# Where a decode kernel keeps gathered keys and values: paired pages, or a region for each

### What does this kernel compute?

```python
def selected_attention(q, kv_sel, valid_sel, kv_own, valid_own):
    s_sel = jnp.einsum('btgrd,btgsd->btgrs', q, kv_sel[..., 0, :])
    ...
    p = masked_softmax(s, valid).astype(kv_sel.dtype)
    ...
    return (jnp.einsum('btgrs,btgsd->btgrd', p[..., :n_sel], kv_sel[..., 1, :])
            + jnp.einsum('btgrs,bsgd->btgrd', p[..., n_sel:], kv_own[..., 1, :]))

def window_attention(q, kv, q_pos, k_pos):
    s = jnp.einsum('...tgrd,...sgd->...tgrs', q, kv[..., 0, :]).astype(jnp.float32) * ATT_SCALE
    ...
    return jnp.einsum('...tgrs,...sgd->...tgrd', p.astype(kv.dtype), kv[..., 1, :])

def merge_and_ffn(x, conv_out, att_out, ...):
    mix = jnp.concatenate([rmsnorm(conv_out, ...), rmsnorm(att_out, ...)], axis=-1) @ w_out
    x = x + mix
    ...
```

### What does the change do?

The first half's keys and values lie in two regions of on-chip memory (`sel_k`, `sel_v`) rather than side by side for each page; the window rows are laid out in DRAM and on the chip by key or value, pair of batch entries and page, and so are kept in one run per partition for each of the two. What later takes their places (`w_out`, the rows of `x`, the second half's window keys and values) is contiguous per partition. The pages of the first half are loaded in the order 0 to 3, all behind the wait for `conv_kept`, and each goes to two places.

```diff
-        win_pages = flat(AQ, 4096).rearrange("p (s n) -> p s n", n=256)
+        sel_both = flat(A1, 16384).rearrange("p (v s n) -> p s v n", v=2, n=P)
+        sel_k, sel_v = sel_both[:, :, 0], sel_both[:, :, 1]
+        win_both = flat(AQ, 4096)
+        win_rows = win_both.rearrange("p (r j m) -> p r j m", r=4, j=4)
         earlier = flat(A4 + TILES * 512, 512).rearrange("p (i j) -> p i j", i=16)
 
         def load_window(sp, pages_of, event):
 
-            sp.dma_start(win_pages.rearrange("p (b j) n -> p b j n", j=4)[:, :, pages_of],
-                         a["state_win_use"][0:16].rearrange("(b j) p n -> p b j n", j=4)[:, :, pages_of])\
+            sp.dma_start(win_rows[:, :, pages_of],
+                         a["state_win_use"][0].rearrange("p (r j m) -> p r j m", r=4, j=4)[:, :, pages_of])\
               .then_inc(sem(event), 16)
+
+        def window_page(b, j, v):
+
+            return win_rows[:, 2 * v + b // 2, j, P * (b % 2):P * (b % 2) + P]
...
-                    load_pages(sp, a["cache_sel"], page_places(sp, a["cache_sel"], b * PAGES),
-                               lambda q: pages[:, PAGES * b + q, :], f"sel_page{b}")
+                    places = page_places(sp, a["cache_sel"], b * PAGES)
+                    for q in range(PAGES):
+                        sp.dma_start(sel_both[:, PAGES * b + q], a["cache_sel"][bass.ds(places[q], 1)]
+                                     .rearrange("a p (v n) -> (a p) v n", v=2)).then_inc(sem(f"sel_page{b}"), 16)
...
-                first_half(2)
-                first_half(3)
                 places = page_places(sp, a["cache_sel"], HALF + 2 * PAGES)
                 load_pages(sp, a["cache_sel"], places, lambda q: early_keys(2, q), "sel_keys2", slice(0, P))
                 sp.wait_ge(sem("conv_kept"), 32)
-                first_half(0)
-                first_half(1)
+                for b in range(4):
+                    first_half(b)
...
-            return pages[:, PAGES * b + 4 * c:PAGES * b + 4 * c + 4, 0:P]
+            return sel_k[:, PAGES * b + 4 * c:PAGES * b + 4 * c + 4]
...
-                return pages[:, PAGES * b + j, 0:P]
-            return pages[:, PAGES * b + j, P:2 * P]
+                return sel_k[:, PAGES * b + j]
+            return sel_v[:, PAGES * b + j]
...
-        w_out_to = [pages[:, 0:32, P:2 * P], pages[:, 32:48, 0:P], flat(A1 + 16384, 2048).rearrange("p (s n) -> p s n", n=P)]
-        mixT = pages[:, 0:16, 0:P].rearrange("p (s k) n -> p s k n", s=2)
-        hT = pages[:, 16:32, 0:P].rearrange("p (s k) n -> p s k n", s=2)
-        xt = pages[:, 32:48, P:2 * P].rearrange("p (s j) n -> p s j n", s=2)
+        w_out_to = [sel_v[:, 0:32], sel_k[:, 32:48], flat(A1 + 16384, 2048).rearrange("p (s n) -> p s n", n=P)]
+        mixT = sel_k[:, 0:16].rearrange("p (s k) n -> p s k n", s=2)
+        hT = sel_k[:, 16:32].rearrange("p (s k) n -> p s k n", s=2)
+        xt = flat(A1 + 8192 + 32 * P, 2048).rearrange("p (s n) -> p s n", s=2)
...
-                    sp.dma_start(w_out_to[part], a["w_out"][512 * (part > 0):512 * (part > 0) + 512]
-                                 .rearrange("(p c) (s m) -> p c s m", c=4, m=P)[:, first:first + n]
-                                 .rearrange("p c s m -> p (c s) m")).then_inc(sem(f"w_out_in{part}"), 16)
+                    sp.dma_start(w_out_to[part].rearrange("p (c s) m -> p c (s m)", c=n),
+                                 a["w_out"][512 * (part > 0):512 * (part > 0) + 512]
+                                 .rearrange("(p c) n -> p c n", c=4)[:, first:first + n])\
+                      .then_inc(sem(f"w_out_in{part}"), 16)
 
                 def load_x(t):
-                    sp.dma_start(xt[:rows(t), t % 2], x_rows[t].rearrange("p (j n) -> p j n", n=P))\
+                    sp.dma_start(xt[:rows(t), t % 2], x_rows[t])\
...
-                sp.dma_start(win_pages[:, :, 0:P], a["state_win_use"][16:32, :, 0:P].rearrange("s p n -> p s n"))\
+                sp.dma_start(win_both[:, 0:2048], a["state_win_use"][1, :, 0:2048])\
...
-                sp.dma_start(win_pages[:, :, P:2 * P], a["state_win_use"][16:32, :, P:2 * P].rearrange("s p n -> p s n"))\
+                sp.dma_start(win_both[:, 2048:4096], a["state_win_use"][1, :, 2048:4096])\
...
-                    dve.tensor_tensor(x_res[:n, t, o:o + 512].rearrange("p (j n) -> p j n", n=P),
-                                      ps[:n, 2 + half, :].rearrange("p (j n) -> p j n", n=P),
-                                      xt[:n, t % 2, 4 * half:4 * half + 4], ALU.add).then_inc(sem(f"merged{half}"), 1)
+                    dve.tensor_tensor(x_res[:n, t, o:o + 512], ps[:n, 2 + half, :], xt[:n, t % 2, o:o + 512], ALU.add).then_inc(sem(f"merged{half}"), 1)
...
-    d["state_win_use"] = by_use(d["state_win"])
+    d["state_win_use"] = by_use(d["state_win"]).reshape(2, 2, 2, 4, P, 2, P)\
+        .transpose(0, 4, 5, 1, 3, 2, 6).reshape(2, P, 4096)
```

More of the change, by code:

```diff
@@ L1390, in _ @@
                 sp.wait_ge(sem("s_scored"), 4)
-                load_pages(sp, a["cache_sel"], late_places["sp", 0], lambda q: pages[:, q, 0:P], "sel_values0",
+                load_pages(sp, a["cache_sel"], late_places["sp", 0], lambda q: sel_k[:, q], "sel_values0",
                            slice(P, 2 * P))
                 sp.wait_ge(sem("s_win_scored"), 1)
-                sp.dma_start(win_pages[:, :, 0:P], a["state_win_use"][16:32, :, 0:P].rearrange("s p n -> p s n"))\
+                sp.dma_start(win_both[:, 0:2048], a["state_win_use"][1, :, 0:2048])\
                   .then_inc(sem("win_keys"), 16)
@@ L1428, in _ @@
                 for b in (1, 3):
-                    load_pages(pool, a["cache_sel"], late_places["pool", b], lambda q: pages[:, PAGES * b + q, 0:P],
+                    load_pages(pool, a["cache_sel"], late_places["pool", b], lambda q: sel_k[:, PAGES * b + q],
                                f"sel_values{b}", slice(P, 2 * P))
@@ L1466, in win_scores @@
                         pe.wait_ge(sem("win_last"), 16)
-                    by_batch(half, WIN_BANK[half], 0, 512, lambda b: win_pages[:, 4 * b:4 * b + 4, 0:P])\
+                    by_batch(half, WIN_BANK[half], 0, 512, lambda b: win_rows[:, b // 2, :, P * (b % 2):P * (b % 2) + P])\
                         .then_inc(sem("s_win_scored"), 1)
@@ L1524, in sel_values @@
                     values(half, 0, terms + [(spT[:32, OWN_SEL], lambda b: v_new[:32, 0, :])])
-                    terms = [(spT[:, PAGES + j], lambda b, j=j: win_pages[:, 4 * b + j, P:2 * P]) for j in range(4)]
+                    terms = [(spT[:, PAGES + j], lambda b, j=j: window_page(b, j, 1)) for j in range(4)]
                     values(half, P, terms + [(spT[:32, OWN_WIN], lambda b: v_new[:32, 1, :])])
@@ L1876, in merge_last @@
                     dve.wait_ge(sem(f"xt_in{NQ % 2}"), 16 * (NQ // 2 + 1))
-                    merged = x_res[:n, NQ, :].rearrange("p (j n) -> p j n", n=P)
-                    dve.tensor_tensor(merged, merged, xt[:n, NQ % 2], ALU.add)\
+                    dve.tensor_tensor(x_res[:n, NQ, :], x_res[:n, NQ, :], xt[:n, NQ % 2], ALU.add)\
                        .then_inc(sem("merged1"), 1)
```

### What did one profiled run look like?

How to read it: one execution, slowest core, us unless ns; L and a number is a source line. 1 busy time by engine, 2 the same in 40 slices (tenths; PEclk the granted TensorE clock), 3 DMA queues, 4 the chain that set the end, 5 groups by cost and what they waited for, 6 DMA issues and landing times. The chain is left out here.

```text
span 1569.0 us, 22334 instructions
## 1 busy us (share of the span) xinstructions
PE 1394.6 (89%) x7470; PEld 821.5 (52%) x7470; DVE 685.8 (44%) x1413; ACT 370.6 (24%) x802; POOL 211.5 (13%) x363
## 2 busy tenths in 40 slices
PE   5999999889889898886999759999999999999950
PEld 3665544489655666555555434455444455444420
DVE  3398688671488777766245450011010011111027
ACT  4000011142366555552111101111111111111112
POOL 0000122153230000024000010111111111111101
PEclk9999999989689999998999869999999999999985
DMA  8500111174443000019311078999999999999935
GB/s 294 214 40 1 41 54 60 55 261 156 148 148 92 28 2 15 1 51 288 118 54 54 34 286 326 397 409 407 416 414 403 417 389 401 403 404 396 404 131 227
DMA packets 99400, 330.94 MB, mean 211 GB/s; under 512 B 12391, under 2 KB 58856, under 8 KB 76467
## 3 DMA queue, kind: packets, MB, share of 16 engines
q1 hardware_dynamic: 83626, 292.88, 48.0%
q0 software_dynamic: 15696, 37.09, 6.8%
HBM read 313.11 MB, written 31.62 MB: 220 GB/s over the span
## 5 line engine op out<-in xcount | busy, mean ns | idle before, releaser
L2118 PE MATMUL ps<-arena 128*128 128x512 f32 x544 | 238.2, 596 | 0.1
L2118 PEld LDWEIGHTS ps<-arena 128*128 128x128 f32 x544 | 102.2, 190 | 135.5 <-issue 135.5
L569 DVE SCALAR_TENSOR_TENSOR arena<-arena 128x1024 f32<-128x1024 f32 x120 | 151.4, 1312 | 1.2
L402 PE MATMUL ps<-arena 128*128 128x512 f32 (+1 forms) x384 | 141.2, 528 | 0.0
L2127 PE MATMUL ps<-arena 128*64 128x256 f32 x1088 | 121.2, 381 | 0.0
L356 PE MATMUL ps<-arena 128*128 128x352 f32 x384 | 115.9, 464 | 4.5 <-issue 4.1
L2171 PE MATMUL ps<-arena 128*128 128x512 f32 x272 | 119.5, 592 | 0.0
L1186 ACT ACTIVATE arena<-ps,arena 128x640 f32<-128x640 f32 (+7 forms) x128 | 89.7, 701 | 108.5 <-DVE arena L1262 103.6
L1584 PE MATMUL ps<-arena 128*128 128x512 f32 x256 | 114.6, 602 | 0.4 <-ACT arena L1693 0.4
L2231 DVE TENSOR_TENSOR arena<-arena,ps 128x512 f32<-128x512 f32 x17 | 11.7, 688 | 225.0 <-PE ps L2118 225.0
L402 PEld LDWEIGHTS ps<-arena 128*128 128x128 f32 x384 | 72.5, 190 | 66.7 <-issue 61.2
(11 more groups left out here) (367 smaller groups left out, 1588.2 us busy)
## 6 DMA issues: line engine op xcount, KB each, us to landing
arena<-in_w_gate SPq DMA_DIRECT2D x34, 2048.0 KB, 8.6
arena<-in_w_up SPq DMA_DIRECT2D x34, 2048.0 KB, 14.5
arena<-in_w_down SPq DMA_DIRECT2D x34, 2048.0 KB
arena<-in_cache_cmp SPq DMA_DIRECT2D x80, 128.0 KB, 2.6
arena<-in_x_prompt SPq DMA_DIRECT2D x16, 512.0 KB, 5.7
arena<-in_cache_sel SPq DMA_DIRECT2D x64, 128.0 KB, 2.9
arena<-scratch_y SPq DMA_DIRECT2D x16, 512.0 KB, 5.6
arena<-in_cache_cmp POOLq DMA_DIRECT2D x48, 128.0 KB, 2.7
```

The source lines that it names most:

```text
L402: mm = pe.matmul(ps[:n, b + o // 512, 0:w], xT[:, k, t * P:t * P + n], w_tm[:, k, o:o + w], start=(k == 0), stop=(k == KT_ - 1))
L569: ins = dve.scalar_tensor_tensor(o, i, dw[:, c, j:j + 1], o, ALU.mult, ALU.add)
L2118: mm = pe.matmul(ps[:, bank, :], xgT_l[:, k, :], w[LARGE][:, k, :], start=(k == 0), stop=(k == KT_ - 1))
```

### What were the times without the change?

| what | value |
|---|---|
| median of 3 runs | 1574.31 us (1573.7 to 1576.0) |
| the profiled execution, its own time | 1570.66 us |
| span of its trace | 1569.0 us |
| granted TensorE clock, mean | 0.944 |
| TensorE busy | 1394.6 us, 89% of the span |
| VectorE busy | 685.8 us, 44% |
| DMA, mean over the span | 211 GB/s |
| packets under 512 B / 2 KB / 8 KB, of 99400 | 12391 / 58856 / 76467 |

### What was expected?

TensorE's chain and the window-value transfer it waits for were taken to set the end of the new tokens' attention; 2.4 + 0.8, about 3.2 us, plus a little from shorter queues, gave 1570.8 us, range 1567.3 to 1574.3 us.

### Faster or slower?

Run time stayed within half a per cent, down by 0.29%.

The changed kernel takes 1569.73 us in the median (before 1573.86 us in the same comparison), a ratio of 0.9971 with a 95% interval of 0.9957 to 0.9984: 2.5 to 6.8 us less. One of the eight runs of the changed kernel took 3665.82 us, in a slow state of the chip, and the ratio leaves it out; without it the median is 1569.36 us. The profiled execution took 1569.36 us by its own time, with a span of 1567.7 us, 1.3 us less than before; that one pair of traces shows less than the medians do.

What follows compares the result with a forecast made beforehand.

Steps and rivals of the forecast that it cites:

- The window values would land 2 to 2.8 us sooner: New tokens' attention, TensorE's 4.39 us stop: second half's window values land in 4.3 to 5.2 us, not 6.9; counted 2.4 us.
- The clock would give back 0.8 us: From 742 to 749 us, granted clock 0.77: a shorter stop may shrink the dip; half of 1.6 us counted, uncertain.
- The products would not speed up: Output projection: shortest and median products both last 592 ns, with weights in blocks or in one run; no gain.
- the early page loads would not disturb: Early page loads, in smaller pieces to two places each, have hundreds of microseconds before they are read; no cost counted.
- the forecast's way to end slower: Early loads in 512-byte pieces, bunched behind `conv_kept`, disturb the prompt's attention by 6 us or more: about 1577.5 us; slower 0.07.

### Why the total was right and its main term wrong

The forecast was 1570.8 us, faster by about 3 us; measured were 1569.73 us and a gain of 2.5 to 6.8 us. The time is right. The sum that led to it is not: its largest term gave nothing, and what made up for that was not in it, so that the total came out near is in good part luck.

- **The window values would land 2 to 2.8 us sooner.** This step failed. The forecast scaled their 6.9 us by the ratio of two other transfers (8.6 us in long runs, 13.7 us in short pieces). Their landing went from 7.0 to 7.2 us and TensorE's stop from 4.39 to 4.66 us. With the window rows alone put back into short pieces the landing was 7.2 us as well, the stop 4.54 us, and the kernel took 1570.4 us, within the noise of the changed one. Holding back the 2 MB issued behind them didn't help either (7.6 us), and there the trace showed what the landing waited for: for its last 3 us the mean share of busy DMA engines was 0.08 to 0.12, so one or two of the 16. Over eight traces the landing was 4.9 to 7.6 us, in two groups (4.9 to 5.9 and 7.0 to 7.6). Long runs of the window values are in both, two kernels of six in the upper one; the two kernels with short pieces are both in the upper one. With one trace of each this doesn't exclude that long runs help at times. Which engines lag, and why, stays open. In the changed kernel's trace nothing of the stop was won.
- **The clock would give back 0.8 us.** This step had the right place, the wrong reason and too small a size. The forecast counted half of the 1.6 us that the stretch of 742 to 749 us could give back; in the two traces the first output projections went from 8.64 to 6.94 us, 1.70 us, all of it granted clock (1.2 GHz before, 2.4 GHz after). The forecast had also taken a shorter stop for the reason. The stop didn't get shorter, and the low clock didn't get less either: over 726 to 756 us the mean granted clock is 0.89 in both traces. It fell on other work. Before, half of the time at 1.2 GHz lay under the full products of the projections; after, all of it lay under the stop's end and the small products behind it.
- **What it was: the long runs of `w_out` and of the rows of `x`.** With these two moved in 512-byte pieces again, and all else as changed, the kernel took 1572.2 us, a ratio of 0.9995 to before (0.9983 to 1.0008): the gain is gone. The window's layout, the two regions, the split page loads and their order were all still new in that kernel. With `w_out` alone in pieces it took 1570.8 us (0.9988), with `x` alone 1569.5 us (0.9978), against 0.9971 for the changed kernel. So the two together carry the gain, `w_out`, which had 3 of the 4 MB in short pieces that are loaded ahead of the first output projection, more of it than `x` by the point values; the intervals of about 0.0013 to either side don't separate the single shares.
- **How it reaches TensorE.** In the three traces with `w_out` in pieces (the kernel before among them) TensorE has a gap of 0.55, 1.12 or 2.49 us near the end of the products of the window values, in which it waits for nothing that the profile shows, and then runs the first output projections at 1.2 GHz for a part of their time: 8.64, 8.48 and 9.32 us. In the five traces with `w_out` in long rows there is no gap, and they take 6.94 us every time. From the end of the stop to the transposes behind these projections, which leaves the landing out, the three take 17.61 to 20.30 us and the five 16.35 to 16.92 us. This is shown, for one trace of each kernel. That the full DMA queues are what delays TensorE in the gap (its instructions come by DMA too: the profile's page of the kernel before lists 41 packets of an instruction queue), and that the gap is what brings the clock down, is argued from this and was not tested by itself. The length of the stop is no better explanation: after stops of 2.33 and 2.85 us, with `w_out` in long rows, the clock fell right at the stop's end; after stops of 2.97 and 3.30 us, with `w_out` in pieces, it fell only some 9 us later, behind the gap.
- **The products would not speed up, and the early page loads would not disturb.** The forecast had the single output-projection product unchanged, and the early page loads, now in smaller pieces, without effect. The first held: the median product takes 593 ns (592 before), and a later row of 16 takes 7.03 us in both. For the second, the new tokens' attention starts at 696.00 us, 0.34 us later than before; over all seven traces with the new page loads it starts between 694.64 and 698.11 us. A delay of 6 us, the forecast's way to end slower, is excluded, one of a microsecond or two is not.
- **What stays open in the sum.** The two traces explain 2.5 us up to the first output projections: 1.70 us of the projections themselves, 0.55 us of the gap before them, and 0.3 us ahead of the stop's end, where a gap of 0.82 us in the first half's products is gone and the stop is 0.27 us longer. The medians differ by 4.1 us; 2.5 us is the lower end of their interval, so the traces need not miss a cause, but they don't show one for the other 1.6 us.

### What carries over to other kernels?

When a transfer's bytes get longer runs, look for the effect in the transfers of most bytes around the critical stretch and not only in the one that ends the wait: here the load that TensorE waited for landed no sooner (7.2 us against 7.0), and with the loads that it never waited for in pieces again the gain of 4 us was gone. Don't scale a single transfer's landing by a ratio from others while the queues are full; read from the DMA share in short stretches whether all engines or only a few are still at work before it lands. And price a dip of TensorE's clock by what runs in it: here the mean clock over 30 us was the same before and after, but the dip cost little under a stop and 1.7 us under a row of full products.

### What did the runs show of the hardware?

- 512-byte pieces kept the DMA engines fully busy at 293 GB/s over 732 to 742 us; with `w_out` and `x` in runs of 4 KB and more the same stretch moved 366 GB/s, 388 GB/s with `x` alone in pieces and 381 GB/s with the window rows alone in pieces.
- A one-megabyte load landed in 7.0 us in 512-byte pieces and in 7.2 us in runs of 8 KB; with nothing issued behind it, 7.6 us, of which the last 3 had a DMA share of 0.08 to 0.12.
- The 184 small products after the stop took 7.1 to 8.5 us up to the transposes behind them in all eight traces: 7.1 and 8.5 us at full clock with gaps of 1.12 and 2.49 us, 7.4 to 7.9 us partly at half clock without a gap, and 8.2 us with both, in the kernel before. Under such small products the low clock cost no more than a gap of about 1 us did.
- The granted clock was 0.50 within 1 us of the end of stops of 2.33 and 2.85 us, and stayed at 1.00 behind stops of 2.97 and 3.30 us until some 9 us later. The length of a stop alone didn't decide it in these traces.
